# Spreading the first-layer tiles of the expert choices over sixteen turns in place of fifteen

## The chip, the cores and the metric

The kernel runs on one core of a Trainium2 chip. The metric is device time in microseconds (us), from launch to the end of the one program. The engines are named as the profile names them: PE is the tensor engine (PEld its weight loads), DVE the vector engine, ACT the scalar engine, POOL the GpSimd engine, SP the sync engine that issues DMAs.

## The reference, cut to what matters

One decoder layer with three token mixers is followed by a feed-forward layer of 16384 single-neuron experts with product keys. For every token and each of eight heads a query is scored against two lists of 128 keys, the 16 best of each list are kept, their 256 sums are formed, and the 16 best of these name the experts.

```
q  = (xb @ wq).reshape(P_BLOCK, P_HEADS, 2, half)
v1, i1 = top_k(einsum(q[:, :, 0], k1), 16);  v2, i2 = top_k(einsum(q[:, :, 1], k2), 16)
sc, sel = top_k(v1[..., :, None] + v2[..., None, :], 16)
gate = softmax(sc);  eidx = i1 * 128 + i2 at sel
act  = gelu(u_tab[eidx] . xb) * gate
out  = sum over k of act * v_tab[eidx]
```

There are 1056 tokens: 1024 of the prompt and 32 of the samples.

## The kernel before, in words

The first 384 tokens (three tiles of 128) are the "row" tokens: for them the rows of the two expert tables that were chosen are gathered by indirect DMA and summed on DVE, one "row job" a gathered tile of 128 by 1024. The other 672 tokens (six tiles) are the "dense" tokens: for them all 128 blocks of 128 experts are multiplied on PE. The first layer of that dense product, gelu(u . x), is made in 128 pieces, here called u tiles. Each takes 48 matmuls (the product of two values that are each split in a rounded and a rest part), two gelus on ACT, and a DMA that keeps the result for later.

`choose_experts` runs twice, in two blocks with barriers around them: first for the row tokens (names beginning with `rowc`), then for the dense tokens (`densec`). PE has room beside the selection on DVE, so 13 of the u tiles are computed in the row choice (`US = 13`), 94 in the dense choice (`UD = 94`) and the last 21 in the stage after it, which builds the gate matrix (`gm`).

In a choice there are sixteen score sets, n = 2 * head + half. In what follows a **turn** n is what PE does between the scores of set n - 1 and those of set n: the u tiles that the list `turns[n]` names and the query tile of set n + 1. A query tile takes as many matmuls as a u tile in the dense choice, so a turn of "seven jobs" is one query tile and six u tiles. A **slot** n is what DVE does with the scores of set n: the 16 best of 128 for every tile of tokens; and for odd n also the sums, the 16 best of 256, the gates and the expert numbers. Slot n runs beside turn n + 1.

`turns` has seventeen entries, 0 to 16. The scores of set n are issued behind turn n, for n below 16; behind turn 16 no scores follow, and the block ends.

Four other lists walk through `turns` in the same order. SP loads the raw weights of each job into two buffers. ACT rounds them (L1630), in a ring of three, when the job three places earlier is done on PE; then it runs the gelus (L1637) and the store (L1639), and behind the jobs of a turn it copies the scores out (L1648). POOL makes the rest part of the weights (L1605, here called a split) and behind each split issues the share of gathers that belongs to it (L2028). Gathers go through six row buffers, so a gather waits until the row job six places before it is done on DVE. In the dense choice DVE does 26 row jobs (L2056, L2058) in an even slot and 16 in an odd one, spread between the steps of the selection (`row_jobs_beside`), and the gathers for slot n are issued in turn n + 1. The row choice has no row jobs.

The softmax of a head needs an exponential on ACT (`exp_gates`, L1542), whose result DVE waits for one head later (`gate_sums`, L1546 to L1550). For the last head ACT's list has it behind the jobs of turn 16, and DVE waits for it at the end of the block.

Of the kernel before, what the change touches and what calls it, by code (L numbers as in the profile page):

```python
# [1481 lines left out]
def choose_experts(nc, m, d, sem, c, r):  # L1482
# [6 lines left out]

    TURNS = 2 * HEADS  # L1490
    turns, e = [[("q", n + 1)] * (n + 1 < TURNS) for n in range(TURNS + 1)], 0
    for n in range(1, TURNS):
        while e < c.count_u * n // (TURNS - 1):
            turns[n].append(("u", e))
            e += 1
    jobs = [("q", 0)] + [job for turn in turns for job in turn]
# [715 lines left out]
def build(nc, d, until=99):  # L2212

    with ExitStack() as ctx:
# [94 lines left out]
        with ExitStack() as peer:  # L2309
            m.row_of, m.row_gate = sb(peer, "row_of", [P, GT, NK], U32), sb(peer, "row_gate", [P, GT, NK])  # L2310
            m.row_hid = sb(peer, "row_hid", [P, GT, NK])
            m.rows = sb(peer, "rows", [P, ROWS, D])
            m.spare = m.rows[:].rearrange("p s e -> p (s e)")
            last_rows = sb(peer, "n_rows2", [P, KT, P])
            m.y_rows = [m.xn[:, :, i * P:i * P + P] for i in range(GT)]
            m.n_rows = [m.xn[:, 4 * i:4 * i + 4, T:TM] for i in range(2)] + [last_rows[:]]
            r = row_sums(nc, m, sem)
            with ExitStack() as dense:
                m.hd = (sb(dense, "hd_high", [P, KT, TD], F32R), sb(dense, "hd_low", [P, KT, TD], F32R))
                with ExitStack() as asked:  # L2320
                    m.hs = (sb(asked, "hs_high", [P, KT, TG], F32R), sb(asked, "hs_low", [P, KT, TG], F32R))
                    norm_and_split(nc, m, sem)
                    c = Mem()
                    c.tag, c.h, c.chunks, c.tiles = "rowc", m.hs, [(0, TG)], list(range(GT))
                    c.e1, c.e2 = (m.spare[:, i * TG:i * TG + TG].rearrange("p (t k) -> p t k", k=P) for i in range(2))
                    c.gate, c.first_u, c.count_u, c.rows = m.row_gate[:], 0, US, None
                    choose_experts(nc, m, d, sem, c, r)
                m.e1, m.e2, m.gate = (sb(dense, x, [P, NT - GT, P]) for x in ("e1", "e2", "gate"))
                c = Mem()
                c.tag, c.h, c.chunks, c.tiles = "densec", m.hd, HALVES, list(range(GT, NT))  # L2330
                c.e1, c.e2, c.gate, c.first_u, c.count_u, c.rows = m.e1, m.e2, m.gate, US, UD, ROWS_TURN
                choose_experts(nc, m, d, sem, c, r)
                if until == 9:
                    return m
                build_gate_matrix(nc, m, d, sem)
            add_outputs(nc, m, d, sem, r)
# [143 lines left out]
```

## Time and profile before

| what | value |
|---|---|
| time, median of three runs | 4231.51 us (4229.27 to 4232.49) |
| time of the profiled execution | 4227.56 us |
| its span, first to last instruction | 4225.7 us |
| PE busy | 3612.4 us (85%) |
| DVE busy | 2823.5 us (67%) |
| POOL busy | 1567.4 us (37%) |
| ACT busy | 1174.6 us (28%) |
| row choice, first query tile to last DVE step | 1548.7 to 1747.7 us |
| dense choice, first query tile to last DVE step | 1755.7 to 2734.4 us |
| gate matrix stage, from | 2734.9 us |

The shares are means over the whole span. The change touches the two choices alone, some 1180 us of it, and these are read by stretches.

### The profile page before, as it was taken

Reading aid. Unit: us, or ns where it says so; the run is one execution under the profiler, and the core shown is the slowest. Engines: PE = TensorE matmul, PEld = TensorE weight load, DVE = VectorE, ACT = ScalarE, POOL = GpSimd, SP = SyncE. Lnnn points to the kernel's source line nnn. Section 1 sums busy time; section 2 is a strip of 40 time slices with the busy share of each in tenths; the row PEclk is TensorE's granted clock in tenths of the full one; section 3 lists DMA queues with packets and bytes.
Section 4 is the critical chain, followed back from the end, with each engine's and each line's share of the span. In section 5 each row is a group of like instructions: output and inputs, shape, how many; then the busy total and the mean of one; then the engine's idle time right before and its main releaser. Section 6 shows DMA issues by size and latency. Waiting matters only on the chain. (4 is left out here: it accounts for less than half of the span.)

```text
span 4225.7 us, 55671 instructions
## 1 busy us (share of the span) xinstructions
PE 3612.4 (85%) x21732; PEld 3374.9 (80%) x21732; DVE 2823.5 (67%) x4880; ACT 1174.6 (28%) x1872; POOL 1567.4 (37%) x1036
## 2 busy tenths in 40 slices
PE   4899876659999959599999999499969999999997
PEld 3899564538888859599999999498869999899897
DVE  3100435452221349788999999878769999999997
ACT  2111424221111134222222222178832211111121
POOL 0000100000000034478887878466633333344443
PEclk8999877569999979799999999799989999999998
DMA  2121010011110213488888878644579999999997
GB/s 94 55 60 39 13 74 21 12 35 40 46 42 29 81 53 114 160 306 292 292 292 278 284 273 286 209 168 171 193 287 343 339 342 333 344 343 341 339 343 246
DMA packets 311787, 804.15 MB, mean 190 GB/s; under 512 B 26546, under 2 KB 123618, under 8 KB 308108
## 3 DMA queue, kind: packets, MB, share of 16 engines
q0 software_dynamic: 111936, 405.47, 27.2%
q1 hardware_dynamic: 180723, 351.20, 24.5%
q10 hardware_dynamic: 18912, 44.65, 2.7%
q8 instruction: 130, 2.13, 0.2%
q14 instruction: 86, 0.70, 0.0%
HBM read 704.34 MB, written 97.39 MB: 190 GB/s over the span
## 5 line engine op out<-in xcount | busy, mean ns | idle before, releaser
L78 PE MATMUL ps<-x_act_high,x_v_high 128*128 128x336 f32 x2048 | 671.3, 328 | 113.9 <-DVE x_v_low L2179 113.7
L80 PE MATMUL ps<-x_act_high,x_v_low 128*128 128x336 f32 x2048 | 667.5, 326 | 0.0
L79 PE MATMUL ps<-x_act_low,x_v_high 128*128 128x336 f32 x2048 | 665.8, 325 | 0.0
L78 PE MATMUL ps<-hd_high,densec_wq_high 128*128 128x336 f32 x1760 | 566.3, 322 | 94.0 <-ACT densec_kept_act L1637 49.9
L2028 POOL DMA_INDIRECT rows<-in_v,row_of x384 | 430.5, 1121 | 491.6 <-DVE xn L2058 418.7
L2028 POOL DMA_INDIRECT rows<-in_u_rows,row_of x384 | 472.2, 1230 | 333.7 <-DVE row_hid L2056 248.5
L80 PE MATMUL ps<-hd_high,densec_wq_low 128*128 128x336 f32 x1760 | 560.1, 318 | 0.0
L79 PE MATMUL ps<-hd_low,densec_wq_high 128*128 128x336 f32 x1760 | 557.3, 317 | 0.0
L2058 DVE SCALAR_TENSOR_TENSOR xn<-rows,row_hid,xn 128x1024 f32<-128x1024 f32 x384 | 521.9, 1359 | 40.1 <-DMA rows<-in_v,row_of 38.5
L78 PEld LDWEIGHTS ps<-x_act_high,x_v_high 128*128 128x128 f32 x2048 | 402.9, 197 | 131.6 <-issue 131.5
L2056 DVE CUSTOM_DVE_ANT_1 rows<-rows,xn 128x1024 f32<-128x1024 f32 x256 | 405.2, 1586 | 77.5 <-DMA rows<-in_u_rows,row_of 76.8
L78 PEld LDWEIGHTS ps<-hd_high,densec_wq_high 128*128 128x128 f32 x1760 | 333.1, 189 | 117.0 <-issue 69.9
L79 PEld LDWEIGHTS ps<-x_act_low,x_v_high 128*128 128x128 f32 x2048 | 401.3, 196 | 0.0
L80 PEld LDWEIGHTS ps<-x_act_high,x_v_low 128*128 128x128 f32 x2048 | 400.1, 195 | 0.0
L1605 POOL TENSOR_TENSOR densec_wq_low<-densec_wq_raw,densec_wq_high 128x1024 fp32r<-128x1024 f32 x110 | 298.4, 2713 | 95.5 <-ACT densec_wq_high L1630 93.7
L79 PEld LDWEIGHTS ps<-hd_low,densec_wq_high 128*128 128x128 f32 x1760 | 333.2, 189 | 0.0
L80 PEld LDWEIGHTS ps<-hd_high,densec_wq_low 128*128 128x128 f32 x1760 | 332.5, 189 | 0.0
L2141 ACT CAST x_act_high<-x_act_raw 128x672 fp32r<-128x672 f32 x128 | 96.8, 756 | 842.4 <-DVE x_act_raw L2168 840.8
L78 PE MATMUL ps<-x_high_again,w_spare 128*128 128x352 f32 x768 | 270.4, 352 | 39.2 <-DVE x_low L1392 30.5
L1874 POOL TENSOR_TENSOR rows<-gm_hot,gm_gate 128x768 f32<-128x768 bf16 x84 | 232.1, 2763 | 133.2 <-DVE gm_hot L1857 133.2
L215 POOL TENSOR_TENSOR hs_low<-n_full,hs_high 128x384 fp32r<-128x384 f32 x4 | 5.3, 1337 | 744.4 <-ACT hd_high L233 744.4
L2188 DVE TENSOR_TENSOR xn<-xn,ps 128x336 f32<-128x336 f32 x512 | 253.3, 495 | 9.3 <-PE ps L80 8.4
(381 smaller groups left out, 7442.6 us busy)
## 6 DMA issues: line engine op xcount, KB each, us to landing
x_v_raw<-in_v SPq DMA_DIRECT2D x128, 512.0 KB, 9.8
densec_wq_raw<-in_u SPq DMA_DIRECT2D x94, 512.0 KB, 4.5
gates<-gm_out SPq DMA_DIRECT2D x21, 2048.0 KB, 7.2
x_g<-gates SPq DMA_DIRECT2D x32, 1344.0 KB, 9.1
x_act_raw<-kept SPq DMA_DIRECT2D x128, 336.0 KB, 5.2
kept<-densec_kept_act ACTq DMA_DIRECT2D x94, 336.0 KB, 5.3
wg_raw<-in_w_m SPq DMA_DIRECT2D x24, 512.0 KB, 3.6
gm_u_raw<-in_u SPq DMA_DIRECT2D x21, 512.0 KB, 8.3
```

What stands on the lines that cost most here:

```text
L78: pe.matmul(out, w[0], x[0], start=first, stop=False)
L79: pe.matmul(out, w[0], x[1], start=False, stop=False)
L80: return pe.matmul(out, w[1], x[0], start=False, stop=last)
L215: eng.tensor_tensor(m.hs[1][:, k, :], full[:, k, 0:TG], m.hs[0][:, k, :].bitcast(F32), ALU.subtract)
L1605: pool.tensor_tensor(w[1][:, j % RING], raw[:, j % 2], w[0][:, j % RING].bitcast(F32), ALU.subtract).then_inc(w_low, 1)
L1874: pool.tensor_tensor(wgt[:, q, 0:G8 - 2], hot2[:, q, :, 0:G8 - 2].rearrange("p n t -> p t n"), gate[:, cols].unsqueeze(2).broadcast_to([P, ...
L2028: pool.indirect_dma_start(m.rows[:, s % ROWS, :], None, src, bass.IndirectOffsetOnAxis(ap=m.row_of[:, t, k:k + 1], axis=0)).then_inc(r.loa ...
L2056: dve.tensor_tensor_reduce(row, row, sums, 1.0, 0.0, ALU.mult, ALU.add, hid[:, t, k:k + 1]).then_inc(r.used, 1)
L2058: dve.scalar_tensor_tensor(sums, row, hid[:, t, k:k + 1], sums, ALU.mult, ALU.add).then_inc(r.used, 1)
L2141: sc.copy(act_high[:, g % 2, i], act_raw[:, g % 2, i]).then_inc(act_highs, 1)
L2188: dve.tensor_tensor(dst, dst, m.ps[:, x % 8, 0:DC], ALU.add).then_inc(added, 1)
```

## The change

The sum that hands out the u tiles runs to turn 16 in place of turn 15, in both choices.

```diff
     TURNS = 2 * HEADS
     turns, e = [[("q", n + 1)] * (n + 1 < TURNS) for n in range(TURNS + 1)], 0
-    for n in range(1, TURNS):
-        while e < c.count_u * n // (TURNS - 1):
+    for n in range(1, TURNS + 1):
+        while e < c.count_u * n // TURNS:
             turns[n].append(("u", e))
             e += 1
     jobs = [("q", 0)] + [job for turn in turns for job in turn]
```

The u tiles of each turn, as the two sums give them:

| choice | turns 1 to 15 before | turns 1 to 16 now |
|---|---|---|
| row, 13 tiles | 0 1 1 1 1 1 1 0 1 1 1 1 1 1 1 | 0 1 1 1 1 0 1 1 1 1 0 1 1 1 1 1 |
| dense, 94 tiles | 6 6 6 7 6 6 6 7 6 6 6 7 6 6 7 | 5 6 6 6 6 6 6 6 5 6 6 6 6 6 6 6 |

No instruction is added or taken away on PE, DVE, POOL and SP; ACT has six more loads of an activation table (1185 rows of its list in place of 1179, some of them grouped). DVE's list is the same, row for row.

ACT's list at the end of the dense choice before: `densec_kept_act` is the gelu of a u tile, `densec_sc` the copy of the last scores, `densec_expo` the exponentials of the last two heads, `row_hid` a gelu for the row jobs.

```order
L1637 ACTIVATE densec_kept_act<-ps 128x336 x2
L1639 DMA kept<-densec_kept_act 128x672
L1637 ACTIVATE densec_kept_act<-ps 128x336 x2
L1639 DMA kept<-densec_kept_act 128x672
L1648 COPY densec_sc<-ps 128x512
L1648 COPY densec_sc<-ps 128x128
L1648 COPY densec_sc<-ps 32x128
L1542 ACT_TABLE_LOAD
L1542 ACTIVATE densec_expo<-densec_expo 128x96 x2
L2039 ACT_TABLE_LOAD
L2039 ACTIVATE row_hid<-row_hid 128x128
```

The same place now, from the copy of the last scores on (here the first of the six tiles of turn 16):

```order
L1648 COPY densec_sc<-ps 128x512
L1648 COPY densec_sc<-ps 128x128
L1648 COPY densec_sc<-ps 32x128
L1542 ACT_TABLE_LOAD
L1542 ACTIVATE densec_expo<-densec_expo 128x96
L1637 ACT_TABLE_LOAD
L1637 ACTIVATE densec_kept_act<-ps 128x336 x2
L1639 DMA kept<-densec_kept_act 128x672
L1630 CAST densec_wq_high<-densec_wq_raw 128x1024
```

Six gelu pairs now stand between the copy of the last scores and the last exponential; the two exponentials, which stood together, are parted, with table loads around them.

POOL's list at the end of the dense choice before: a split is `densec_wq_low`, a gather `rows`. These are the last two splits and what follows them.

```order
L2028 DMA rows<-in_v,row_of 128x1024
L1605 TENSOR_TENSOR densec_wq_low<-densec_wq_raw,densec_wq_high 128x1024
L2028 DMA rows<-in_u_rows,row_of 128x1024
L2028 DMA rows<-in_v,row_of 128x1024
L2028 DMA rows<-in_u_rows,row_of 128x1024
L2028 DMA rows<-in_v,row_of 128x1024
L1605 TENSOR_TENSOR densec_wq_low<-densec_wq_raw,densec_wq_high 128x1024
L2028 DMA rows<-in_u_rows,row_of 128x1024
L2028 DMA rows<-in_v,row_of 128x1024
```

Behind them come 18 more gathers and the end of the block. The same place now, the last three splits and the end of the block:

```order
L1605 TENSOR_TENSOR densec_wq_low<-densec_wq_raw,densec_wq_high 128x1024
L2028 DMA rows<-in_u_rows,row_of 128x1024
L2028 DMA rows<-in_v,row_of 128x1024
L1605 TENSOR_TENSOR densec_wq_low<-densec_wq_raw,densec_wq_high 128x1024
L2028 DMA rows<-in_u_rows,row_of 128x1024
L2028 DMA rows<-in_v,row_of 128x1024
L2028 DMA rows<-in_u_rows,row_of 128x1024
L1605 TENSOR_TENSOR densec_wq_low<-densec_wq_raw,densec_wq_high 128x1024
L2028 DMA rows<-in_v,row_of 128x1024
L2028 DMA rows<-in_u_rows,row_of 128x1024
L2028 DMA rows<-in_v,row_of 128x1024
L1538 UNCONDITIONAL_BRANCH
```

Splits now go on to the end of the block, with two or three gathers behind each.

## Rows read from the trace of the kernel before

**Rows 1.** Waits of DVE in the row choice, 1592.6 to 1748: total, times, longest.
```profile
DVE rowc_top L1714 <- ACT rowc_sc L1648: 3.5, 1, 3.5
```

**Rows 2.** Busy by engine (PE, PEld, DVE, ACT, POOL), row choice behind that wait.
```profile
1592.60:1747.70 155.10, 133.83 (x854) 133.36 (x852) 152.10 (x595) 57.31 (x85) 48.79 (x20) 0.95 0.25 86
```

**Rows 3.** Busy time by slot of the dense choice; each window begins with a slot.
```profile
core 0: us, PE busy (x) PEld busy (x) DVE busy (x) ACT busy (x) POOL busy (x), PEclk, DMA share, GB/s
1796.00:1859.40 63.40, 60.24 (x387) 58.69 (x386) 45.94 (x101) 16.85 (x26) 56.21 (x36) 1.00 0.93 331
1859.40:1915.70 56.30, 53.14 (x340) 51.59 (x340) 56.13 (x145) 12.93 (x23) 34.94 (x24) 1.00 0.76 255
1915.70:1971.90 56.20, 53.04 (x340) 51.48 (x339) 44.33 (x104) 13.62 (x24) 49.78 (x32) 1.00 0.93 322
1971.90:2033.10 61.20, 57.41 (x367) 55.61 (x366) 60.66 (x147) 18.96 (x29) 47.54 (x27) 1.00 0.79 261
...
2090.80:2148.50 57.70, 54.54 (x350) 52.99 (x349) 56.03 (x146) 17.03 (x27) 45.49 (x25) 1.00 0.77 259
...
2206.20:2272.20 66.00, 62.21 (x398) 60.41 (x397) 61.40 (x138) 19.00 (x29) 48.04 (x27) 1.00 0.76 253
2272.20:2329.90 57.70, 54.54 (x350) 52.99 (x349) 51.25 (x88) 14.18 (x23) 49.70 (x31) 1.00 0.89 308
2329.90:2388.40 58.50, 55.34 (x355) 53.78 (x354) 58.18 (x139) 17.05 (x27) 43.89 (x25) 1.00 0.76 260
...
2446.30:2511.40 65.10, 61.30 (x392) 59.51 (x391) 60.52 (x139) 18.93 (x29) 47.88 (x27) 1.00 0.75 252
...
2569.10:2627.50 58.40, 55.24 (x354) 53.68 (x353) 58.12 (x139) 17.03 (x26) 43.81 (x25) 1.00 0.79 260
2627.50:2684.60 57.10, 52.78 (x337) 50.91 (x335) 45.37 (x90) 11.52 (x22) 47.76 (x33) 1.00 0.92 318
2684.60:2734.40 49.80, 0.00 (x0) 0.00 (x0) 49.46 (x141) 3.38 (x5) 9.37 (x10) 0.52 0.43 131
```

**Rows 4.** Who waited for whom on DVE, 1796 to 2735: total, times, longest.
```profile
DVE rows L2056 <- DMA rows<-in_u_rows,row_of: 58.6, 34, 4.7
DVE densec_top L1714 <- ACT densec_sc L1648: 23.7, 12, 4.3
DVE xn L2058 <- DMA rows<-in_v,row_of: 9.1, 11, 1.4
```

**Rows 5.** POOL in order of time in slot 8: start, length, what.
```profile
2274.11 1.94 POOL L2028 DMA_INDIRECT rows<-in_u_rows,row_of  x1 [4.10 <-DVE row_hid L2056]
2276.06 2.75 POOL L1605 TENSOR_TENSOR densec_wq_low<-densec_wq_raw,densec_wq_high 128x1024 fp32r<-128x1024 f32 x1
2278.97 1.76 POOL L2028 DMA_INDIRECT rows<-in_v,row_of  x1 [0.15 <-issue]
...
2329.44 0.94 POOL L2028 DMA_INDIRECT rows<-in_v,row_of  x1 [0.30 <-issue]
```

**Rows 6.** The same view of PE, 1796 to 2735.
```profile
PE ps L1824 <- PEq L1538: 50.9, 1, 50.9
```

**Rows 7.** ACT in order of time at the end of the dense choice.
```profile
2720.25 1.28 ACT L2039 ACT_TABLE_LOAD   x1
```

**Rows 8.** The splits alone (L1605), busy time and count, in three slots.
```profile
2206.20:2272.20 66.00, 22.77 (x8) 1.00 0.76 253
2329.90:2388.40 58.50, 20.92 (x7) 1.00 0.76 260
2627.50:2684.60 57.10, 13.03 (x5) 1.00 0.92 318
```

**Rows 9.** DVE in order of time: the first step of slot 15.
```profile
2684.56 1.25 DVE L1714 MAX8 densec_top<-densec_sc 128x8 f32<-128x128 f32 x6 [3.31 <-ACT densec_sc L1648]
```

**Rows 10.** Busy time and granted clock at the start of the gate matrix stage.
```profile
2734.90:2740.00 5.10, 4.54 (x18) 3.32 (x18) 0.69 (x1) 3.84 (x18) 0.00 (x0) 0.50 0.54 206
2746.00:2751.00 5.00, 5.00 (x22) 5.00 (x23) 1.41 (x2) 3.38 (x5) 2.78 (x1) 0.50 0.01 3
```

## The prediction

> **What bounds the kernel now.** The change moves u tiles inside the two choices and nothing else, so I read these two stretches and ask in each which engine the others wait for.
>
> In the row choice it is DVE. Behind its one wait of 3.5 us for scores [rows 1] DVE waits for nothing until the block ends: from 1592.6 to 1747.7 it is busy 152.1 of 155.1 us, PE 133.8 [rows 2]. Scores that come earlier find DVE still at the slot before.
>
> In the dense choice three engines go nearly in step. The table by slot [rows 3] is to be read by its lengths. A slot beside seven PE jobs takes 56.2 to 58.5 us, one beside eight takes 61.2 to 66.0. In a slot of 57.7 us PE shows 350 matmuls, seven times 48 and the scores; one job more makes 66.0 and 398, so a job is worth 8.3 us of PE. Even slots (26 row jobs) and odd ones (16) are limited differently. In an even slot DVE is busy only 44 to 51 us and the rest is waiting for gathered rows, 58.6 and 9.1 us in all [rows 4]. These rows come from POOL: in slot 8 POOL issues 24 gathers and 7 splits from 2274.1 to 2330.4 almost without a break, once DVE has freed the first row buffer [rows 5]. In an odd slot with seven splits DVE is busy 56 to 58 of 56 to 58 us: DVE itself is the limit. Waits of DVE for scores, the only ones in which PE is clearly late, come to 23.7 us in twelve waits, the longest 4.3 [rows 4]. They lie where the turn had eight jobs, and at the last turn.
>
> Then the tail: behind the last scores PE is idle for 50.9 us [rows 6] while DVE does slot 15 alone, 49.8 us, with no split beside it [rows 3].
>
> **The change part by part.** Times are taken from the profiled execution, 4227.56 us, which is 3.95 us under the median of the three runs, 4231.51.
>
> *Row choice: 0.* By the table of turns no score set has more tiles ahead of it than before, and sets 6, 7 and 11 to 15 have one less, so they are at most earlier. DVE has no wait to lose behind 1592.6 [rows 1], and up to there (turns 1 to 5) nothing moves. One tile now follows the last scores; PE's work for it ends about when PE ended before, while DVE has some 20 us left. ACT reloads the table for the exponential behind it, 1.28 us by the loads that the trace shows [rows 7], and DVE still has its expert numbers to form before it needs the result. Bounds: 0 to 1.3 us lost, taken as 0.
>
> *Dense choice, three turns of eight jobs become seven (turns 4, 8, 12, beside slots 3, 7, 11).* These slots took 61.2, 66.0 and 65.1 us. Odd slots with seven jobs took 56.3, 57.7, 58.5 and 58.4 [rows 3], mean 57.7. Gain 192.3 - 173.1 = 19.2 us. This is less than three jobs of PE (24.9), as slot 3 began with DVE behind PE.
>
> *Two later turns of seven jobs become six (turns 9 and 15, beside slots 8 and 14).* PE alone would give 8.3 us each. POOL does not: it keeps its 26 gathers. A split and the pause behind it stand 2.9 us from the next gather [rows 5], and slot 14, which has only five splits [rows 8], still took 57.1 us, of which 3.3 were the wait for the next scores [rows 9]. So with six splits I put an even slot at 54.5, between slot 2 with seven splits and hardly a wait for scores (56.2) and 53.8 for slot 14 without its wait. Gain 57.7 + 57.1 - 109.0 = 5.8 us; bounds 2 and 16.6.
>
> *Turn 1, seven jobs to six, beside slot 0.* Slot 0 took 63.4 us with DVE busy 45.9 and the DMA engines at 0.93 [rows 3]: it waits for gathered rows and tile loads. One load fewer helps a little; 2 us, bounds 0 and 8.3.
>
> *Waits for scores in the remaining slots.* Four even slots of 57.7 (4, 6, 10, 12; row of slot 8 stands for them) against 56.2 in slot 2 leave 1.5 us each, 6 in all, if PE is now early enough. PE's need up to the last scores falls by six jobs, 49.8 us, more than the terms so far take away, so it should be. But the six row buffers tie POOL, and through the splits PE, to DVE, so PE cannot run far ahead. I take 4; bounds 0 and 8.
>
> *The last selection gets company: a loss.* Slot 15 now runs beside turn 16, six tiles. DVE's work in it is that of the other odd slots, which shows what company costs: DVE busy 49.5 us without a split (slot 15), 56.0 to 58.2 with seven (slots 1, 5, 9, 13), 61.4 with eight (slot 7) [rows 3, 8]. That is 0.9 to 1.5 us a split; at 1.25, six cost 7.5 us. Bounds 5.5 and 9. What else could be late there: PE's six jobs end 49.8 us behind the last scores, against some 57 for DVE. The last exponential now stands behind the last gelu on ACT, with a table load of 1.28 us [rows 7], so it is ready at about 52, and DVE asks for it at the very end. Behind it on ACT stands only the gelu for the row jobs, which nobody in this block needs. Cover: about 5 us; if it is gone, each further microsecond of PE is one of the block.
>
> A rule bears on this term. The Trainium skill, page "SBUF — State Buffer", section "Who interferes with whom", says that a DVE instruction with two SBUF inputs and a GpSimd instruction that reads SBUF exclude each other for the whole instruction, and whoever comes second blocks fully. By that alone each split could hold DVE for its whole length, and the loss would be twice mine. The trace agrees only in part: a split of slot 9 is 20.92 / 7 = 3.0 us long [rows 8] and costs DVE under half of that.
>
> *The gate matrix stage.* It starts with PE at half its clock: granted 0.50 (1.2 GHz) from 2734.9 to 2751 behind the long idle time [rows 10]. Now PE is idle for perhaps 7 to 10 us only before it. Whether the clock then holds no row tells. If it held, at most half of PE's 4.54 and 5.00 us in these stretches would go, 4.8 us; I take 0.
>
> **Sum.** 19.2 + 5.8 + 2 + 4 - 7.5 = 23.5 us. 4227.56 - 23.5 = 4204.1 for a profiled execution; 4231.51 - 23.5 = 4208.0 for the median.
>
> **The rivals.**
>
> *PE sets the pace (gain about 42).* If the row waits of even slots come only from splits that wait for PE, POOL follows when PE is faster, and the last scores come the whole 49.8 us earlier; less 7.5 that is 42.3: 4189. For it: slots beside seven jobs come back to 57.7 us again and again [rows 3]. Against it: POOL's unbroken row of instructions in slot 8 [rows 5], and DVE's odd slots without slack. 0.12.
>
> *Only the waits go (gain about 5).* DVE's work is the same in sum, the splits too. If slots 7 and 11 lose the longest wait, 4.3 us each, all three eight-job slots one split (3 x 1.25), and the rest comes back as waits for rows, then 12.4 - 7.5 = 4.9 us stay: 4226.6, no change that can be told. For it: in an even slot the rows, not the scores, come last. Against it: the eight-job slots are 3 to 8 us longer than the seven-job ones by their whole length, and PE's need falls in them too. 0.12.
>
> *DVE and POOL exclude each other more than so far (gain about 13).* Six splits at full length, 6 x 3.0 = 18 in place of 7.5, leave 23.5 - 10.5 = 13.0: 4218.5. In slot 15 as in every odd slot the two-input steps are a part of DVE's list, and there the price was below 1.5. The Trainium skill's rule named above is this rival. 0.06.
>
> *Slower: the tail hangs on PE.* Turn 16 is fed by splits that stand behind gathers, which wait for row buffers that DVE frees only as slot 15 goes on. If each of the six tiles were held so, the last gelu, the last exponential and then DVE's last three steps would follow DVE's selection. Were the whole of the six jobs (49.8 us) to follow the last row job, the block would end some 45 us later than with the cover, and 45 - 23.5 = 21 us would be lost: 4253. It decides from a PE end 32 us behind DVE's need (23.5 and the 0.2%). Against it: the same order of splits and gathers holds in every odd turn, and PE keeps 57.7 us there. 0.04.
>
> **How the numbers follow.** My forecast has 0.60, its own range 4200 to 4216 (terms at their nearer bounds); a still different mixture 0.06. The predicted median is 4208. The range 4190 to 4222 leaves out nearly all of the first rival's far end, the rival in which only the waits go, and the slower one: below 2 in 10. About 0.2%, 8.5 us, is what a measurement of this kernel can tell from no change, so faster means under 4223.0: the forecast, PE's pace and the port give 0.78, and of the remaining mixtures I count 0.06 with them, 0.84; no change 0.12; slower 0.04.
>
> **What would show it.** Right: no wait of DVE for scores in the later slots of the dense choice; slots 3, 7 and 11 at 57 to 59 us; slots 8 and 14 at 54 to 55; the last slot at 56 to 59 with PE busy in it; the row choice as long as before to 1.5 us; PE's idle time at the end of the dense choice under 12 us in place of 50.9. Wrong: even slots of six or seven jobs near 50 us (PE's pace), a last slot above 62 (the port), or DVE waiting at its end for the last exponential (the tail).

## The result and the profile after

The changed kernel takes 4209.51 us (median of five runs, 4206.93 to 4211.75), the kernel before 4231.51 (five runs, 4229.27 to 4234.07): ratio 0.9948, interval 0.9937 to 0.9960, so 17 to 27 us are gained and 22.0 by the medians. Forecast were 23.5.

The profiled executions differ by less: span 4225.7 before, 4209.9 after, 15.8 us. That of before (4227.56 us) lies 3.95 us below its kernel's median, that of the changed kernel (4211.75) 2.24 above. So the places found below add up to about 16 and not to 22; the 6 us between are the scatter of single executions.

Busy time by slot of the dense choice after the change, the answer to [rows 3] (each window begins with the first step of slot 0, 3, 7, 8, 11, 13, 14, 15):

```profile
core 0: us, PE busy (x) PEld busy (x) DVE busy (x) ACT busy (x) POOL busy (x), PEclk, DMA share, GB/s
1795.30:1854.50 59.20, 52.28 (x320) 50.87 (x319) 48.77 (x102) 13.32 (x22) 52.53 (x33) 0.94 0.90 315
...
1971.30:2032.20 60.90, 57.74 (x371) 56.16 (x370) 60.62 (x147) 17.70 (x27) 36.71 (x25) 1.00 0.77 251
...
2199.20:2257.60 58.40, 55.24 (x355) 53.69 (x354) 58.13 (x139) 17.00 (x26) 44.27 (x26) 1.00 0.79 264
2257.60:2317.80 60.20, 56.82 (x365) 55.41 (x365) 52.01 (x90) 15.73 (x25) 53.35 (x33) 1.00 0.90 312
...
2432.30:2494.00 61.70, 58.34 (x372) 56.50 (x372) 61.42 (x138) 17.77 (x28) 37.13 (x26) 1.00 0.77 251
...
2549.60:2604.60 55.00, 51.84 (x332) 50.28 (x331) 54.73 (x139) 16.52 (x26) 45.89 (x26) 1.00 0.85 281
2604.60:2662.60 58.00, 52.21 (x333) 50.31 (x331) 49.42 (x90) 14.91 (x24) 50.86 (x33) 1.00 0.91 316
2662.60:2720.30 57.70, 39.67 (x240) 38.44 (x240) 57.34 (x142) 11.78 (x20) 21.53 (x16) 0.87 0.55 180
```

Two things are to be seen. Slot 15 is now a slot with company, 57.7 us in place of 49.8, as forecast. But the slots between do not settle at PE's 57.7: odd ones with the same seven jobs and the same DVE list lie between 54.7 (slot 5) and 61.7 (slot 11), DVE busy throughout in each, and the even slots 8 and 14, beside six-job turns, are no shorter than before.

The waits of DVE in the dense choice, the answer to [rows 4] (total, times, longest):

```profile
DVE rows L2056 <- DMA rows<-in_u_rows,row_of: 52.7, 32, 3.9
DVE xn L2058 <- DMA rows<-in_v,row_of: 19.3, 12, 2.4
DVE densec_top L1714 <- ACT densec_sc L1648: 4.4, 5, 2.1
```

Waits for scores fall from 23.7 to 4.4 us; waits for gathered rows stay (67.7 in sum before, 72.0 now). The idle time of PE at the end, [rows 6] before:

```profile
PE ps L1824 <- PEq L1538: 14.9, 1, 14.9
```

It falls from 50.9 to 14.9. The last exponential on ACT and the step of DVE that needs it (L1546):

```profile
2708.07 0.28 ACT L1542 ACTIVATE densec_expo<-densec_expo 128x96 f32<-128x96 f32 x1
```

```profile
2719.52 0.25 DVE L1546 TENSOR_REDUCE densec_tot<-densec_expo 128x6 f32<-128x96 f32 x1
```

It is ready 11 us before it is asked for, so the cover of the tail holds. The gate matrix stage starts as in [rows 10], at a granted clock of 0.50:

```profile
2720.80:2726.00 5.20, 4.54 (x18) 3.31 (x18) 0.69 (x1) 3.97 (x19) 0.00 (x0) 0.50 0.61 202
```

### The profile page after: what moved, and what is told of

Read it like the earlier page. It is cut to its first block and busy times, and to the rows that moved or that the text cites. A ratio compares the mean times of both kernels' runs of the same rounds, so it can differ in the third digit from the quotient of the medians.

```text
span 4209.9 us, 55675 instructions
## 1 busy us (share of the span) xinstructions
PE 3620.1 (86%) x21732; PEld 3379.4 (80%) x21732; DVE 2824.1 (67%) x4880; ACT 1178.0 (28%) x1876; POOL 1554.3 (37%) x1036
## 5 line engine op out<-in xcount | busy, mean ns | idle before, releaser
L2058 DVE SCALAR_TENSOR_TENSOR xn<-rows,row_hid,xn 128x1024 f32<-128x1024 f32 x384 | 538.8, 1403 | 49.3 <-DMA rows<-in_v,row_of 47.3
L1605 POOL TENSOR_TENSOR densec_wq_low<-densec_wq_raw,densec_wq_high 128x1024 fp32r<-128x1024 f32 x110 | 285.1, 2592 | 55.7 <-ACT densec_wq_high L1630 53.8
```

The lines of the kernel that those rows point to most:

```text
L1605: pool.tensor_tensor(w[1][:, j % RING], raw[:, j % 2], w[0][:, j % RING].bitcast(F32), ALU.subtract).then_inc(w_low, 1)
L2058: dve.scalar_tensor_tensor(sums, row, hid[:, t, k:k + 1], sums, ALU.mult, ALU.add).then_inc(r.used, 1)
```

## The experiments

The base is the changed kernel unless said otherwise. "Dense choice" is the length from the first step of slot 0 to the last gate step in the profiled execution: 938.5 us before, 924.9 after. Ratios are to the kernel before, run beside each on the same chip.

| run | median us (lowest to highest, runs) | ratio, 95% | dense choice |
|---|---|---|---|
| e1_row_only | 4225.28 (4221.12 to 4234.75, 11) | 0.9992 (0.9984 to 1.0001) | 939.3 |
| e2_six_each | 4204.42 (4200.19 to 4217.07, 5) | 0.9955 (0.9942 to 0.9968) | 911.2 |
| e3_no_last_splits | 4208.13 (4198.02 to 4218.26, 6) | 0.9949 (0.9935 to 0.9962) | 917.6 |
| e4_no_splits | 4177.63 (4177.39 to 4180.76, 4) | 0.9882 (0.9867 to 0.9896) | 892.7 |
| e5_dve_splits | 4183.23 (4181.78 to 4184.62, 4) | 0.9890 (0.9875 to 0.9904) | 894.8 |
| e6_after_again | 4207.96 (4204.23 to 4235.81, 12) | 0.9954 (0.9941 to 0.9966) | 924.6 |
| e7_rows8 | 4157.90 (4153.30 to 4191.60, 6) | 0.9844 (0.9819 to 0.9870) | 906.1 |
| e8_dve_splits_15 | 4227.15 (4222.93 to 4232.92, 11) | 0.9996 (0.9987 to 1.0005) | 935.9 |
| e9_rows8_15 | 4186.17 (4185.19 to 4188.77, 4) | 0.9896 (0.9881 to 0.9911) | 939.8 |
| e10_rows8_dve | 4137.49 (4134.40 to 4139.11, 5) | 0.9781 (0.9768 to 0.9794) | 891.8 |

### e1_row_only: the row choice alone is spread

```diff
-    for n in range(1, TURNS + 1):
-        while e < c.count_u * n // TURNS:
+    last = TURNS - 1 if c.rows else TURNS
+    for n in range(1, last + 1):
+        while e < c.count_u * n // last:
```

> Only the row choice spreads its tiles over sixteen turns; the dense choice stays as before. My theory (DVE has no wait to lose in the row choice): no change, -3 to +3 us against before, and the row choice ends within 1.5 us of 1747.7 in the profile. Rival (part of the 22 us came from the row choice or from the stages behind it): 5 to 10 us faster than before.

The time moves by 3 us, which by itself cannot be told from none. The length of the row choice can: 196.1 us against 199.0. Over all kernels it is 199.0 to 199.4 in the three with the old list for the row choice (before, e8, e9) and 195.6 to 196.6 in the nine with the new one. So the row choice gains about 2.9 us, which the prediction excluded. DVE waits no less there; its own steps get shorter. Two kinds of step (number, then shortest/median/longest ns) in the kernel before:

```profile
L1742 DVE CAST rowc_idf<-rowc_idx x16: 186/190/1386, 1565.9 to 1733.6; 128x48 bf16<-128x48 uint32 x16
L1770 DVE TENSOR_TENSOR rowc_picked<-rowc_picked,rowc_idf x8: 957/2000/3046, 1580.2 to 1743.6; 128x1536 bf16<-128x1536 bf16 x8
```

and in the changed kernel:

```profile
L1742 DVE CAST rowc_idf<-rowc_idx x16: 187/189/1101, 1567.3 to 1732.1; 128x48 bf16<-128x48 uint32 x16
L1770 DVE TENSOR_TENSOR rowc_picked<-rowc_picked,rowc_idf x8: 958/959/3045, 1581.6 to 1742.1; 128x1536 bf16<-128x1536 bf16 x8
```

The same step lasts 0.96 or 3.05 us. What makes it long is to be seen at a cast of the kernel before, in order of time on DVE and on POOL:

```profile
1588.79 0.19 DVE L1742 CAST rowc_idf<-rowc_idx 128x48 bf16<-128x48 uint32 x1
...
1639.14 0.28 DVE L1718 FIND_INDEX8 rowc_idx<-rowc_top,rowc_sc 128x8 uint32<-128x128 f32 x1
...
1641.55 0.28 DVE L1730 FIND_INDEX8 rowc_idx<-rowc_top,rowc_sc 128x8 uint32<-128x128 f32 x1
...
1642.13 1.39 DVE L1742 CAST rowc_idf<-rowc_idx 128x48 bf16<-128x48 uint32 x1
```

```profile
1641.08 2.40 POOL L1605 TENSOR_TENSOR rowc_wq_low<-rowc_wq_raw,rowc_wq_high 128x1024 fp32r<-128x1024 f32 x1 [5.29 <-ACT rowc_wq_high L1630]
```

The split runs from 1641.08 to 1643.48. The index search inside it takes 0.28 us as it does outside; the cast, 0.19 us long elsewhere, ends with the split, at 1643.52. Moving tiles between turns moves the splits in time, and so which steps they meet: in sum the casts take 2.6 us less than before, L1770 2.1 less, L1744 2.2 more.

### e2_six_each: six tiles in each of turns 1 to 15, four in turn 16

```diff
-        while e < c.count_u * n // TURNS:
+        while e < (min(6 * n, c.count_u) if c.rows else c.count_u * n // TURNS):
```

> Dense choice: six tiles in each of turns 1 to 15 and four in turn 16, so turns 1 and 9 keep seven jobs, and only the eight-job turns and turn 15 lose one. My theory after reading the changed kernel's trace (a turn of six jobs gains nothing beside an even slot, it only lets PE run ahead of DVE, and then splits fall on row jobs): as fast as the changed kernel or up to 8 us faster, 22 to 30 us under before; slot 8 near 57.7, slot 9 near 58, slot 11 under 60, the last slot near 55. Rival (each tile moved behind the last scores is worth its share of PE's need): four sixths of the changed kernel's gain, 15 us under before.

The dense choice of the profiled execution, which is the shortest of the five, is 911.2 us, and its slots 2 to 13 lie between 56.2 and 58.4. With no six-job turn among the first fourteen the spread of the odd slots is gone in this execution. Turn 15 has six jobs, as in the changed kernel, and here slot 14 beside it took 52.6 us. The last slot, beside four tiles, took 52.8. In time the kernel isn't told from the changed one (0.9955 against 0.9948), its interval doesn't shut out the rival's 15 us either, and its runs fall in two groups, 4200 to 4205 and 4214 to 4217.

### e3_no_last_splits and e4_no_splits: splits cut down

In e3 the splits of turn 16, in e4 all of the dense choice but the first three work on an eighth of their columns, so both kernels leave out most of the rest part of these weights (the diff is e4's; e3 has `j >= len(jobs) - len(turns[TURNS])`):

```diff
-                    pool.tensor_tensor(w[1][:, j % RING], raw[:, j % 2], w[0][:, j % RING].bitcast(F32),
+                    k = 1 if c.rows and j >= RING else KT
+                    pool.tensor_tensor(w[1][:, j % RING, 0:k], raw[:, j % 2, 0:k], w[0][:, j % RING, 0:k].bitcast(F32),
```

> The changed kernel, with the splits of turn 16 of the dense choice cut to an eighth of their columns, so that the rest part of six weight tiles is left out for the most part; PE, ACT, the loads and the gathers stay. My theory (the last slot grew by splits that hold DVE's row jobs): slot 15 falls from 57.7 to 50 to 52 us, the time by 5 to 8 us under the changed kernel. Rival (it grew by the company of PE, the loads, or the gathers): slot 15 stays at 56 to 58, and the time that of the changed kernel.

Slot 15 of e3:

```profile
2665.50:2715.40 49.90, 40.33 (x240) 39.09 (x240) 49.55 (x141) 13.63 (x21) 13.23 (x15) 0.93 0.62 210
```

It is 49.9 us with PE at work beside it all the same, against 57.7. So the whole loss of the last slot, 7.8 us, comes from splits. Of the six splits of turn 16 only four run in slot 15 of the changed kernel. These are its slots 14 and 15, splits alone (busy time and count):

```profile
2604.60:2662.60 58.00, 15.32 (x6) 1.00 0.91 316
2662.60:2720.30 57.70, 9.61 (x4) 0.87 0.55 180
```

The four are busy for 9.61 us, and DVE's slot is 7.8 us longer, 1.95 a split. The time of the whole isn't told from the changed kernel's, since its runs spread over 20 us.

> The changed kernel, with all splits of the dense choice but the first three cut to an eighth of their columns, so the rest part of the weights is left out for the most part. My theory (splits cost twice: they hold row jobs on DVE, and they queue ahead of the gathers on POOL): row jobs of 1.2 to 1.4 us with none above 2, odd slots bound by PE at 57.7, even slots with 7 jobs also at PE's 57.7 but with DVE waiting for scores; the last scores up to 20 us earlier than in the changed kernel and the last slot at 50, 20 to 30 us under the changed kernel in all. Rival (even slots are limited by the transfer of the gathered rows, not by POOL's list): even slots stay at 55 to 57 with waits for rows, turns of six jobs gain nothing, and the whole is 10 to 15 us under the changed kernel.

Slots 3, 8 and 15 of e4:

```profile
1960.10:2017.80 57.70, 54.54 (x350) 52.99 (x349) 48.96 (x147) 16.96 (x26) 27.34 (x24) 1.00 0.75 257
2248.70:2298.20 49.50, 46.98 (x302) 45.67 (x301) 38.57 (x89) 12.29 (x21) 38.92 (x32) 1.00 0.90 338
2637.10:2687.90 50.80, 44.41 (x281) 42.89 (x279) 49.92 (x141) 13.76 (x21) 15.44 (x14) 1.00 0.56 190
```

With the splits cut down PE sets the pace from slot 2 to slot 14: seven-job slots take 57.7 us, DVE is busy 49.0 of them in slot 3, slots 8 and 14 beside six jobs take 49.5 and 50.3, and DVE waits 117.1 us for scores. By the ratios this is some 28 us below the changed kernel.

### e5_dve_splits and e8_dve_splits_15: the splits move to DVE

POOL keeps the gathers alone. e5 has sixteen turns, e8 the fifteen of before. The core of the edit (DVE does a split between its own steps):

```diff
+                if c.rows:
+                    gather_rows(pool, m, d, r, upto(TURNS - 1))
+                    return
...
+                    if c.rows:
+                        splits_upto(firsts[slot + 1] + int(len(turns[slot + 1]) * part + 1e-6) + 2)
...
+                        dve.wait_ge(w_high, j + 1)
+                        dve.tensor_tensor(w[1][:, j % RING], raw[:, j % 2], w[0][:, j % RING].bitcast(F32),
+                                          ALU.subtract).then_inc(w_low, 1)
```

> The changed kernel, with the splits of the dense choice made by DVE between its own steps in place of POOL, so that no split can meet a row job and POOL only gathers. My theory (splits on POOL cost DVE the rest of their length whenever they meet a step with two inputs, and they delay gathers): odd slots 57 to 58 (49 and seven splits of 1.15), even slots at PE's pace of 57.7, turns of six jobs near 50, the last slot 57: 20 to 30 us under the changed kernel. Rival (DVE is the limit by its amount of work, however it is met): DVE has 110 more steps, no gain or up to 20 us over the changed kernel.

Slots 3, 8 and 15 of e5:

```profile
1960.70:2018.40 57.70, 54.55 (x350) 52.99 (x349) 56.48 (x154) 16.96 (x26) 21.21 (x16) 1.00 0.67 225
2249.20:2300.30 51.10, 48.57 (x313) 47.27 (x312) 44.84 (x95) 13.81 (x22) 38.06 (x26) 1.00 0.96 347
2637.60:2692.00 54.40, 44.33 (x281) 42.81 (x279) 54.05 (x145) 14.54 (x22) 13.18 (x11) 0.98 0.57 198
```

DVE now does 110 subtractions more, 1.2 us each, and the block is shorter by 30 us: its steps are held no longer (the longest row job is 1.29 us, 4.13 in the changed kernel). From slot 3 on the slots beside seven jobs take 56.7 to 57.7, PE's pace, and the kernel is 24.7 us below the changed one of the same chip (e6).

> The kernel before (fifteen turns) with the splits of the dense choice on DVE as in the run above. My theory (the spread moves PE's work, 49.8 us of it; with the splits on POOL most of that is lost again in slots that DVE and POOL bound; with PE as the only bound it should all come through but for the longer last slot): last scores near those of before, the last slot near 50, the time within 10 us of before; so the spread is worth 35 to 45 us here in place of 22. Rival (the spread is worth the same 22 us whatever bounds the slots): 18 to 26 us over the run above.

With fifteen turns the same move gives nothing (ratio 0.9996). Slot 7 of e8, beside eight jobs, is PE's 66 us with DVE 7.8 us idle:

```profile
2204.60:2270.50 65.90, 62.12 (x398) 60.32 (x397) 58.10 (x146) 18.94 (x29) 21.67 (x16) 1.00 0.67 228
```

So with splits on DVE the sixteen turns are worth 4227.15 - 4183.23 = 43.9 us on one chip, twice what they are worth with splits on POOL.

### e6_after_again: the changed kernel once more

> The changed kernel once more, for a second profile beside the others of this chip. My theory: 17 to 26 us under before; odd slots again spread between 55 and 62 by where the splits meet the row jobs, the last slot 55 to 59, the row choice 2 to 4 us shorter than before. Rival (the slot lengths of the first profile were chance): slots 8 and 14 near 54.5 and slots 3, 7, 11 near 57.7, as forecast.

The time repeats: 22.8 us below before. The slots do not. Slots 3, 5, 8 and 13 of this execution:

```profile
1973.40:2029.00 55.60, 52.44 (x336) 50.89 (x335) 55.32 (x148) 16.46 (x26) 42.25 (x26) 1.00 0.83 278
2087.00:2147.70 60.70, 57.54 (x369) 55.99 (x368) 60.42 (x145) 17.43 (x28) 36.49 (x25) 1.00 0.76 253
2260.50:2319.10 58.60, 54.35 (x340) 52.98 (x339) 50.50 (x89) 15.14 (x24) 51.75 (x33) 0.97 0.91 317
2546.80:2607.70 60.90, 57.10 (x366) 55.30 (x364) 60.63 (x139) 17.50 (x28) 36.36 (x25) 1.00 0.79 254
```

Slot 3, 60.9 us in the first execution, is 55.6 here, slot 13 60.9 in place of 55.0. Which odd slots are the long ones changes from one execution to the next; that some are long does not.

### e7_rows8 and e9_rows8_15: eight row buffers in place of six

```diff
-ROWS = 6
+ROWS = 8
```

> The changed kernel with eight row buffers in place of six, so gathers may run eight row jobs ahead of DVE. If the tie through the row buffers is what lengthens the slots: waits for rows in even slots fall from some 8 us to under 5, 5 to 15 us under the changed kernel. My theory (it is the splits meeting row jobs, and POOL's list in even slots): odd slots stay spread between 55 and 62, and the time moves by no more than 6 us either way.

This expectation was wrong: the kernel is 50.1 us below the changed one of the same chip. The dense choice gives 18.5 of it (against e6). Slots 8, 14 and 11:

```profile
2256.90:2309.00 52.10, 49.57 (x319) 48.26 (x318) 48.80 (x90) 12.98 (x21) 46.19 (x29) 1.00 0.94 325
2595.00:2647.30 52.30, 49.14 (x315) 47.58 (x314) 49.04 (x90) 13.26 (x22) 46.38 (x29) 1.00 0.94 331
2421.70:2481.70 60.00, 56.84 (x365) 55.28 (x364) 59.73 (x138) 17.02 (x26) 46.83 (x28) 1.00 0.81 272
```

Now the even slots beside six jobs come down to 52, DVE's own work with little waiting (waits for rows 27.8 us in the whole dense choice against 72.0); the odd ones stay long, the splits being where they were. The last stage, which sums the gathered rows and the dense product, gives 38.6 us more (1118.3 to 1079.7); the spans of the profiled executions differ by 55 us. The waits of DVE in it, in the changed kernel,

```profile
DVE xn L2058 <- DMA rows<-in_v,row_of: 28.0, 25, 2.1
DVE rows L2056 <- DMA rows<-in_u_rows,row_of: 10.9, 8, 1.7
```

38.9 us in sum, are not in its list with eight buffers.

> The kernel before (fifteen turns) with eight row buffers, to tell what the spread is worth there. If the six buffers are what kept the turns of six jobs from gaining: with eight the spread is worth more than 22 us, 26 to 34, so this kernel is at 4184 to 4192. Rival (the buffers help the stages alike, the spread is worth what it was): 18 to 24 us over the run with eight buffers and sixteen turns, 4176 to 4182.

With fifteen turns eight buffers leave the dense choice as it was (939.8) and shorten the last stage alike (1119.3 to 1077.8). The sixteen turns are worth 29 us with eight buffers by the medians, each against its own kernel before, 22 by the two ratios: in or below the expected stretch, and not told from the 22 us with six.

### e10_rows8_dve: sixteen turns, eight buffers, splits on DVE

> The changed kernel with eight row buffers and the splits of the dense choice on DVE. If PE alone bounds the dense choice once the splits are on DVE, the buffers add nothing there (dense choice 890 to 896 us from the first slot on) and all of their gain comes from the last stage, some 38 us: 4140 to 4150. Rival (buffers and splits relieve different slots of the dense choice): dense choice under 885 us, 4125 to 4135.

4137.49 us, 2.2% below the kernel before and 72 us below the changed one; the time lies between the expected stretch and the rival's, the dense choice in the expected one. The whole dense choice:

```profile
1795.00:2687.00 892.00, 828.96 (x5268) 804.84 (x5268) 811.74 (x1988) 236.28 (x374) 488.78 (x331) 0.99 0.82 294
```

PE is busy 829 of 892 us there, and from slot 3 on the slots stand at 57.3 to 57.7 beside seven jobs and 49.9 to 54.4 beside six. e10 is hardly faster in this block than e5 (891.8 and 894.8; slot 0 alone is 4.2 us shorter): once the splits are off POOL, PE is the limit and the buffers hardly matter to it.

## Why the prediction was right, and where its terms were not

The forecast of 4208.0 met 4209.51. What bounds the block was right, but that the sum came out so near is luck: its terms fell apart and made up for each other. Gains in us (the two profiled executions of the changed kernel against [rows 3]):

| term | forecast | first | second (e6) |
|---|---|---|---|
| row choice | 0 | 2.5 | 2.9 |
| slots 3, 7, 11 | 19.2 | 11.3 | 25.1 |
| slots 8, 14 | 5.8 | -3.4 | 0.2 |
| slot 0 | 2 | 4.2 | 1.4 |
| nine other slots | 4 | 9.2 | -5.3 |
| slot 15 | -7.5 | -7.9 | -7.5 |
| sum | 23.5 | 15.9 | 16.8 |

The medians give 22.0 and 22.8. Both profiled executions are longer than the median of their runs (by 2.2 and 4.5 us), and that of before is shorter; in which slots an execution of median length gains the rest, no profile shows.

**Right: what bounds the block, and the last slot.** Waits for scores all but vanish, slot 15 loses 7.8 us to splits (e3; forecast 7.5), and the tail stays covered, by 11 us in place of 5. PE's idle time at the end fell to 14.9 us, forecast under 12. PE's 49.8 us do not come back in full, because DVE and POOL are nearly as late as PE.

**Wrong step: "So with six splits I put an even slot at 54.5".** Slots 8 and 14 took 60.2 and 58.0, then 58.6 and 56.0. The figure gave each of them the splits of the turn beside it, one fewer than a turn of seven jobs. The splits don't keep to that slot. Splits alone, slot 8 before, slot 8 after, and slot 8 of e7:

```profile
2272.20:2329.90 57.70, 17.90 (x7) 1.00 0.89 308
2257.60:2317.80 60.20, 18.19 (x7) 1.00 0.90 312
2256.90:2309.00 52.10, 16.43 (x6) 1.00 0.94 325
```

Slot 8 keeps its seven, and it is slot 9 that has six; slot 14 has six where it had five [rows 8], since two of turn 16's splits now run there (e3). The row buffers are the other part. In slot 8 POOL, once it has begun, does not wait for DVE; in an odd slot it waits up to 23 us for buffers, so it can't begin the even slot with gathers ahead. With eight buffers slots 8 and 14 took 52.1 and 52.3 (e7); with six and the splits cut down 49.5 and 50.3 (e4). So neither six buffers nor full splits make them long alone, and both together do not every time: slot 14 of e2 took 52.6. The prediction had named the tie through the buffers, but only to bound another term.

**Wrong step: the row choice at 0, bounds "0 to 1.3 us lost".** It asked only which waits DVE could lose. It gained 2.5 to 2.9 us because the splits met other steps (e1).

**Wrong size, right sum: "0.9 to 1.5 us a split".** That "six cost 7.5 us" met 7.8 is luck, as four splits at 1.95 us made it up (e3). It is no price of one split, and so "mean 57.7" for the odd slots was no level that slots 3, 7 and 11 would go to. A piece of slot 3 in the first execution after the change, DVE and then POOL:

```profile
1977.51 3.80 DVE L2056 CUSTOM_DVE_ANT_1 rows<-rows,xn 128x1024 f32<-128x1024 f32 x1
...
1982.87 1.20 DVE L2056 CUSTOM_DVE_ANT_1 rows<-rows,xn 128x1024 f32<-128x1024 f32 x1
...
1985.38 3.40 DVE L2056 CUSTOM_DVE_ANT_1 rows<-rows,xn 128x1024 f32<-128x1024 f32 x1
```

```profile
1977.83 2.38 POOL L1605 TENSOR_TENSOR densec_wq_low<-densec_wq_raw,densec_wq_high 128x1024 fp32r<-128x1024 f32 x1
...
1985.29 2.39 POOL L1605 TENSOR_TENSOR densec_wq_low<-densec_wq_raw,densec_wq_high 128x1024 fp32r<-128x1024 f32 x1
```

The first split ends at 1980.21 and the row job at 1981.31, 1.10 us later; the third row job too ends 1.10 us behind its split (1987.68 and 1988.78). The second meets no split and takes 1.20. In the dense choices before and after, 184 row jobs are held in this way and end 1.08 to 1.20 us behind a split. Another 78 meet a split and keep their 1.19 to 1.27 us, and there it is the split that ends later, by 2.2 us or more, nearly its whole length of 2.4. So one of the two stands still while the other runs. A split that falls on searches and maxima costs DVE nothing; an odd slot costs what the order of the moment makes of it. Of slot 11's 61.7 us row jobs beyond their usual length are 12.6, of slot 13's 55.0 they are 4.0 and other held steps 1.9. Without these both come to 49 us, close to the 49.9 of slot 15 without its splits (e3).

What the order depends on can be seen in slot 11, on DVE and then on POOL, with POOL's waits in that slot:

```profile
2444.61 1.20 DVE L2056 CUSTOM_DVE_ANT_1 rows<-rows,xn 128x1024 f32<-128x1024 f32 x1
...
2447.12 3.40 DVE L2058 SCALAR_TENSOR_TENSOR xn<-rows,row_hid,xn 128x1024 f32<-128x1024 f32 x1
```

```profile
2446.08 0.94 POOL L2028 DMA_INDIRECT rows<-in_u_rows,row_of  x1 [0.96 <-DVE row_hid L2056]
2447.03 2.39 POOL L1605 TENSOR_TENSOR densec_wq_low<-densec_wq_raw,densec_wq_high 128x1024 fp32r<-128x1024 f32 x1
```

```profile
POOL rows L2028 <- DVE row_hid L2056: 15.1, 7, 4.3
POOL rows L2028 <- DVE xn L2058: 7.9, 5, 2.0
```

A row job frees a buffer, POOL issues the gather that waited for it, and the split behind that gather begins as DVE reaches its next row job. Where POOL waited 23 us for buffers in an odd slot with seven splits (slots 3 and 11, and slots 5 and 13 of e6), the slot took 60.7 to 61.7 us; where it waited 3 to 10 us (5, 7, 13; 3, 7, 11 of e6), 54.7 to 58.4. Slot 1, at 19.7 us of waits in both, took 60.0 and 59.1. That the waits cause the long slots was not tried by itself, and with eight buffers, where POOL hardly waits, slot 11 still took 60.0.

Here the rival "DVE and POOL exclude each other more than so far" had the mechanism right and the price wrong. Exclusion is complete for the steps that it touches, but it takes four splits of 2.4 us in slot 15, of which DVE lost 7.8 us, and not six of 3.0; the 3.0 us of slot 9 hold time in which the split itself stood still. The rule of the Trainium skill, page "SBUF — State Buffer", section "Who interferes with whom", agrees with these rows in that one of the two stands still; my reading that the trace "agrees only in part" took a mean over both kinds of step for the exclusion itself. Which of the two is held can't be read off the recorded starts: 22 of the 184 held row jobs began ahead of their split, the first one above by 0.32 us.

**The rival "PE sets the pace" (gain 42.3).** It failed for this kernel and is what happens when the splits leave POOL: 43.9 us between e8 and e5. So what separates 22 from 44 us are the splits on POOL: they hold DVE's row jobs and stand in line with the gathers. e4 (splits cut down) and e5 (splits on DVE) free both at once; how much each does alone was not tried apart. "Only the waits go" fell with 22 us, the slower rival with the 11 us of cover.

## What to carry to other kernels

When work is spread more evenly over an engine, ask for each engine that runs beside it whether it can follow: here the splits on POOL took half of what PE gave (22.8 us in place of 43.9). Work that belongs to a turn need not run beside it, so count it in the slot where the trace has it. The price of an instruction that excludes another engine's is read from the pairs that overlap, not from a mean by stretch; if the order of the two is not fixed, the price of a single stretch is not either, and only the sum should be forecast. An edit upstream that removes no wait can still change the length of a stretch by which steps then coincide, so its bounds reach to both sides of nothing.

## What the runs showed of the hardware that was not expected

A cast with one input, 128x48 from uint32 to bf16 and 0.19 us long, is held by a subtraction on POOL as a two-input step is: in the kernel before six of its sixteen casts in the row choice overlap a split, and they took 0.78 to 1.39 us, each ending within 0.05 us of the split. The Trainium skill's section named above says that a cast can run in a mode that uses both ports and then excludes GpSimd; the trace agrees. Searches and maxima over 128 values, 0.28 us each, keep their length inside a split.
